# A two-block network on one core: input x loaded in three pieces between the first weight tiles, and the last product block taken by token halves

## The edit

x comes in three pieces of columns (512, 512, 1024), each with both token halves, and the pieces stand between the first three weight tiles on SyncE's queue. The identity and the first 96 columns of the table of vectors are issued on ScalarE's queue; the rest of the table comes with the constants, whose loads share one semaphore. TensorE does four idle products on the identity before the first two transposes and five after them, and takes the other transposes between the first tiles. In the last block of `dn2_2` the first token half is accumulated to its end before the second begins; gate, residual, squares, norm and store are done for each half by itself, the second half's store in four pieces. The table of the square root is loaded in block 1 of that stage instead of near its start.

```diff
+        HOOKS_X = {-1: (0,), 0: (1,), 1: (2, 3), 2: (4, 5), 3: (6, 7)}
+        X_PIECES = (slice(0, 512), slice(512, 1024), slice(1024, D))
+        LAST_0 = ((0, 1024), (1024, 2048))
+        LAST_1 = ((0, 512), (512, 1024), (1024, 1536), (1536, 2048))
+        LAST_0_ACT, LAST_1_ACT = (0,), (1,)
 ...
+                            if p.name == "in1" and isinstance(i, int) and i == 0 and b == 0 and 1 <= t < len(X_PIECES):
+                                x_piece(t)
                             tile(src, p, i, p.main_at(b, t))
 ...
-            load(ca[:, 0:P], t_in["const_a"][:, 0:P], "ident")
-            for t in range(TC):
-                load(h[:, t, :], t_in["x"][t * P:(t + 1) * P, :], f"x{t}")
-            load(vec[:, :], t_in["vec"], "vec")
+            def x_piece(n):
+                cols = X_PIECES[n]
+                load(h[:, :, cols], t_in["x"][:, cols].rearrange("(t p) c -> p t c", p=P), f"x{n}")
+
+            x_piece(0)
 ...
+            def keep_awake(times):
+                for _ in range(times):
+                    pe.matmul(PSA[:, 7, 0:P], ident, ident, start=True, stop=True)
+
+            def by_halves(p, i, b, nblk):
+                pe.wait_ge(acc_free, nblk - 1)
+                for tt in range(TC):
+                    s_ = slice(tt * P, (tt + 1) * P)
+                    for t in range(p.per_block):
+                        wh, wl = weights(p, i, b, t)
 ...
+                            mm = product(PSA[:, p.bank(b) + tt, :], ahi[:, k, s_], alo[:, k, s_], wh[:, c], wl[:, c], k == 0, k == p.k - 1)
+                        if tt:
+                            mm.then_inc(tile_used, 1)
+                    if not tt:
+                        mm.then_inc(B["last_half"], 1)
 ...
             pe.wait_ge(ld["ident"], 16)
-            for t in range(TC):
-                pe.wait_ge(ld[f"x{t}"], 16)
-            transposes(0, range(4))
-            stream(BY["in1"], u0=0, between=rest_of_transposes(BY["in1"], 0))
+            keep_awake(4)
+            transposes(0, (0, 1))
+            keep_awake(5)
+            stream(BY["in1"], u0=0, between={(0, t): lambda t=t: transposes(0, (2 * t + 2, 2 * t + 3)) for t in range(3)})
 ...
+            between = {"in1": {(0, 7): mix_squares}, ..., "dn2_2": {(1, 2): lambda: root_table(2)}}
+            act.dma_start(ca[:, 0:P], t_in["const_a"][:, 0:P]).then_inc(ld["ident"], 16)
+            act.dma_start(vec[:, 0:NV_FIRST], t_in["vec"][:, 0:NV_FIRST]).then_inc(ld["vec"], 16)
 ...
-                    first = {p.lead - 1: lambda: (flush(), root_table(2))}
+                    first = {p.lead - 1: flush}
 ...
+                if p.name == "dn2_2" and nb == p.blocks - 1:
+                    for t in range(TC):
+                        dve.wait_ge(B["last_half"], 1) if t == 0 else dve.wait_ge(tile_used, end)
+                        ch.link(TT(gtmp[:, t, :], PSA[:, b0 + t, :], gtb[:, cols], ALU.mult))
+                        ins = TT(h[:, t, cols], gtmp[:, t, :], h[:, t, cols], ALU.add)
 ...
+                        ch.link(TT(hg[:, t, cols], h[:, t, cols], gfin[:, cols], ALU.mult))
+                        last_norm(t, *((LAST_1, LAST_1_ACT) if t else (LAST_0, LAST_0_ACT)))
```

More of the change, by code:

```diff
@@ L75 @@
 OFF_V, NV = offsets(VEC)
+NV_FIRST = 6 * KD
 class Phase:
@@ L364, in program @@
         a_ready = sem("a_ready")
-        ld = {n: sem("ld_" + n) for n in ("ident", "x0", "x1", "const", "vec", "cb", "lev", "wf", "xc", "ws", "wlr", "gf", "bl", "gh", "c", "gs", "gt", "out")}
+        ld = {n: sem("ld_" + n) for n in ("ident", "x0", "x1", "x2", "vec", "cb", "lev", "xc", "ws", "wlr", "gf", "bl", "gh", "c", "gs", "gt", "out")}
         act_step, dve_step, evac_step = sem("act_step"), sem("dve_step"), sem("evac_step")
@@ L384, in program @@
             "lv_done", "eb_exp", "qb_done", "kt_ready", "kt_exp", "kt_done", "s1_ready", "s1_done", "go_ready", "go_done",
-            "mt_ready", "mt_act", "mt_dve", "mr_exp", "mr_rev", "gc_ready", "gc_done", "mv_ones", "hl_zero", "hl_hi", "hl_lo", "mask_done", "arg_ready", "int_ready",
+            "last_half", "mt_ready", "mt_act", "mt_dve", "mr_exp", "mr_rev", "gc_ready", "gc_done", "mv_ones", "hl_zero", "hl_hi", "hl_lo", "mask_done", "arg_ready", "int_ready",
             "w_act", "qi_done", "ms_ready", "sw_done", "mo_ready", "den_done", "mo_out", "mo_add", "ss_done", "rs_var", "rs_std", "ws_low",
@@ L414, in program @@
         HOOKS = {0: (0,), 1: (1, 2), 2: (3,), 3: (4, 5), 4: (6,), 5: (7,)}
-        LAST = ((0, 0), (0, 1), (1, 0), (1, 1))
+        HOOKS_X = {-1: (0,), 0: (1,), 1: (2, 3), 2: (4, 5), 3: (6, 7)}
[3 more added lines that the diff above has]
+        LAST_0_ACT, LAST_1_ACT = (0,), (1,)
+        LOADED = 16 * 5
         STREAMS = [p for p in PH if isinstance(p, Phase)]
@@ L455, in tp_banks @@
                 return (4, 5, 6, 7, 0, 1, 2, 3)
+            if j == 0:
+                return (2, 3, 4, 5, 6, 7, 2, 3)
             return ((4, 5, 6, 7) if j == 2 else (2, 3, 5, 7)) * 2
@@ L551, in extra @@
                 if p.name == "in1":
-                    load(ca[:, P:], t_in["const_a"][:, P:], "const")
+                    load(ca[:, P:], t_in["const_a"][:, P:], "cb")
                     load(lev_in[:, :], t_in["levels"], "lev")
@@ L555, in extra @@
                     load(cb[:, :], t_in["const_b"], "cb")
-                    load(wf[:, :, :, :], t_in["w_fourier"], "wf")
+                    load(wf[:, :, :, :], t_in["w_fourier"], "cb")
+                    load(vec[:, NV_FIRST:], t_in["vec"][:, NV_FIRST:], "cb")
                     load(colA[:, 4, :], t_in["g_heads"], "gh")
@@ L589, in _ @@
                     stream(p)
[L590 to L593, removed]
+            for t, pieces, on_act in ((0, LAST_0, LAST_0_ACT), (1, LAST_1, LAST_1_ACT)):
+                for n, (c0, c1) in enumerate(pieces):
+                    if n in on_act:
+                        sp.wait_ge(B["fin_act"], t + 1)
+                    else:
+                        sp.wait_ge(B["fin_done"], (len(LAST_0) - len(LAST_0_ACT)) * t + sum(m not in on_act for m in range(n + 1)))
+                    sp.dma_start(out[t * P:(t + 1) * P, c0:c1], h[:, t, c0:c1]).then_inc(ld["out"], 16)
+            sp.wait_ge(ld["out"], 16 * (len(LAST_0) + len(LAST_1)))
         @block.tensor
@@ L657, in narrow_parts @@
                 return {(0, 4): lambda: narrow(x, 0), (0, 6): lambda: narrow(x, 1), (1, 1): lambda: narrow(x, 2)}
+            def keep_awake(times):
[7 more added lines that the diff above has]
+                        wh, wl = weights(p, i, b, t)
+                        for kk in range(2):
+                            k = 2 * t + kk
+                            if k >= p.k:
+                                continue
+                            c = slice(kk * 512, kk * 512 + 512)
+                            mm = product(PSA[:, p.bank(b) + tt, :], ahi[:, k, s_], alo[:, k, s_], wh[:, c], wl[:, c], k == 0, k == p.k - 1)
[3 more added lines that the diff above has]
+                        mm.then_inc(B["last_half"], 1)
             def stream(p, u0=None, a0=None, between={}):
@@ L668, in body @@
                         new = first and b == 0
+                        if p.name == "dn2_2" and b == p.blocks - 1:
+                            by_halves(p, i, b, nblk)
+                            continue
                         for t in range(p.per_block):
@@ L727, in transposes @@
                         pe.wait_ge(B["mo_add"], H)
-                    if n >= 4 and j != 1:
+                    if j == 0 and n >= 6:
+                        pe.wait_ge(u_ready, n - 5)
+                    elif n >= 4 and j > 1:
                         pe.wait_ge(u_ready, 8 * j + n - 3)
+                    if j == 0 and n % 2 == 0 and n < 6:
+                        pe.wait_ge(ld[f"x{n // 2}"], 16)
                     for kk in range(2):
@@ L752, in _ @@
             pe.wait_ge(ld["ident"], 16)
-            for t in range(TC):
-                pe.wait_ge(ld[f"x{t}"], 16)
-            transposes(0, range(4))
-            stream(BY["in1"], u0=0, between=rest_of_transposes(BY["in1"], 0))
-            pe.wait_ge(ld["const"], 16)
-            pe.wait_ge(ld["cb"], 32)
-            pe.wait_ge(ld["wf"], 16)
+            keep_awake(4)
+            transposes(0, (0, 1))
+            keep_awake(5)
+            stream(BY["in1"], u0=0, between={(0, t): lambda t=t: transposes(0, (2 * t + 2, 2 * t + 3)) for t in range(3)})
+            pe.wait_ge(ld["cb"], LOADED)
             pe.wait_ge(acc_free, BY["out1"].blk0)
@@ L1078, in part_square, with last_deviation, last_scaled @@
                    accum_out=part[:, t, nb:nb + 1]).then_inc(sq_part, 1)
+            def last_deviation(t):
+                act.wait_ge(varr, len(SUMMED) + t)
+                AF(stat[:, 6, 2 + t:3 + t], stat[:, 6, t:t + 1], ACT.Sqrt, scale=1.0 / D, bias=cst[:, 63:64]).then_inc(stdd, 1)
+            def last_scaled(t, pieces, on_act):
+                act.wait_ge(B["inv_done"], t + 1)
+                for n in on_act:
```

(66 more changed lines are left out.)

## The program it belongs to

```python
u = rmsnorm(x, norm_mix_g)                       # x: 256 x 2048
proj = u @ w_in                                  # the first weight stream
...                                              # attention, Fourier mix, MLP; second block with two scans
u_gate, u_val = split(h2 @ w_up_2)
y = (silu(conv3x3(u_gate) + conv_b) * u_val) @ w_down_2
h = h + gt2 * y
out = rmsnorm(h, g_final_2)                      # 256 x 2048
```

## The kernel as it stood

| what | value |
| --- | --- |
| time before, median of three | 2446.46 us |
| time of the profiled execution | 2447.49 us |
| its span in the trace | 2445.7 us |
| PE busy | 2386.6 us (98%) |
| DVE busy | 1686.0 us (69%) |
| ACT busy | 1134.6 us (46%) |
| share of PE in the chain that ended last | 93% |
| mean DMA rate, first 30 us | 305 GB/s |
| window 2432.20 to 2445.70 us: PE, DVE, ACT busy | 0.00, 5.43, 5.21 us |

### One profiled run, no edit

How to read it: one execution, slowest core, us unless ns; L and a number is a source line. 1 busy time by engine, 2 the same in 40 slices (tenths; PEclk the granted TensorE clock), 3 DMA queues, 4 the chain that set the end, 5 groups by cost and what they waited for, 6 DMA issues and landing times.

```text
span 2445.7 us, 31233 instructions
## 1 busy us (share of the span) xinstructions
PE 2386.6 (98%) x12012; PEld 2018.7 (83%) x12012; DVE 1686.0 (69%) x2069; ACT 1134.6 (46%) x1403; POOL 0.2 (0%) x4
## 2 busy tenths in 40 slices
PE   8998999999999999999999999899999999999997
PEld 6887888888888888887788887777888888888886
DVE  5435688877877877647467745674788658875785
ACT  5434545445445346544354444363444434443443
POOL 0000000000000000000000000000000000000000
PEclk9999999999999999999999999999999999999999
DMA  8662677877878877549459866045566666666664
GB/s 294 194 193 74 228 258 282 302 281 284 290 276 293 294 277 281 171 144 370 163 181 355 314 191 201 14 122 188 155 189 189 193 210 188 188 193 190 190 186 132
DMA packets 136036, 532.97 MB, mean 218 GB/s; under 512 B 19041, under 2 KB 19169, under 8 KB 122737
## 3 DMA queue, kind: packets, MB, share of 16 engines
q1 hardware_dynamic: 135920, 531.38, 64.4%
HBM read 529.21 MB, written 2.11 MB: 217 GB/s over the span
## 4 chain that ended last, share of the span: by engine, by line
PE 93%; DVE 3%; ACT 1%; issue 1%; DMA 1%; SPq 0%; ACTq 0%; DVEq 0%
PE PSA L705 22%; PE PSA L608 18%; PE PSA L610 18%; PE PSA L609 18%; PE PSA L701 6%; PE PSA L708 6%; DMA raw<-in_w_in 1%; PE PSA L743 1%; PE PSA L926 1%; DVE XX L1964 0%; DVE u L1822 0%; PE PSA L1016 0%; PE PSA L653 0%; PE PSA L888 0%; PE PSA L770 0%
## 5 line engine op out<-in xcount | busy, mean ns | idle before, releaser
L1698 DVE TENSOR_TENSOR wlo<-raw,whi 128x1024 fp32r<-128x1024 f32 x788 | 933.0, 1217 | 397.5 <-ACT whi L1165 396.3
L1165 ACT ACTIVATE whi<-raw 128x1024 fp32r<-128x1024 f32 x788 | 800.3, 1052 | 496.9 <-DMA raw<-in_w_down 182.6
L705 PE MATMUL PSA<-u,whi 128*128 128x512 f32 x2400 | 573.8, 391 | 0.0
L705 PEld LDWEIGHTS PSA<-u,whi 128*128 128x128 f32 x2400 | 440.8, 188 | 85.3 <-DVE u L1822 0.2
L608 PE MATMUL PSA<-whi,u 128*128 128x512 f32 x1088 | 428.2, 394 | 7.6 <-DVE wlo L1698 5.1
L610 PE MATMUL PSA<-whi,u 128*128 128x512 f32 x1088 | 426.1, 392 | 0.0
L609 PE MATMUL PSA<-wlo,u 128*128 128x512 f32 x1088 | 425.8, 391 | 0.0
L608 PE MATMUL PSA<-whi,ahi 128*128 128x512 f32 x856 | 333.4, 389 | 0.0
L609 PE MATMUL PSA<-wlo,ahi 128*128 128x512 f32 x856 | 333.0, 389 | 0.0
L610 PE MATMUL PSA<-whi,alo 128*128 128x512 f32 x856 | 333.0, 389 | 0.0
L608 PEld LDWEIGHTS PSA<-whi,u 128*128 128x128 f32 x1088 | 205.8, 189 | 54.7 <-issue 6.0
(11 more groups left out here) (299 smaller groups left out, 1368.8 us busy)
## 6 DMA issues: line engine op xcount, KB each, us to landing
raw<-in_w_up SPq DMA_DIRECT2D x300, 512.0 KB, 3.7
raw<-in_w_in SPq DMA_DIRECT2D x208, 512.0 KB, 4.3
raw<-in_w_down SPq DMA_DIRECT2D x192, 512.0 KB, 4.2
mod_slot<-in_w_mod_rows SPq DMA_DIRECT2D x90, 1024.0 KB, 6.1
raw<-in_w_out SPq DMA_DIRECT2D x64, 512.0 KB, 3.6
raw<-in_w_down2b SPq DMA_DIRECT2D x20, 512.0 KB, 3.6
raw<-in_w_mod SPq DMA_DIRECT2D x12, 512.0 KB, 4.3
h<-in_x SPq DMA_DIRECT2D x2, 1024.0 KB, 6.2
```

The costliest lines, as they stand in the source:

```text
L705: mm = pe.matmul(both, wh[:, c], u_pair[:, k, :], start=k == 0, stop=k == KD - 1)
L1165: AF(whi[:, n % SLOTS, 0:w], raw[:, n % SLOTS, 0:w], ACT.Copy).then_inc(hi_done, 1)
L1698: TT(wlo[:, n % SLOTS, 0:w], raw[:, n % SLOTS, 0:w], whi[:, n % SLOTS, 0:w], ALU.subtract).then_inc(lo_done, 1)
```

## Expected

TensorE was taken to bound the whole kernel, with 93% of the chain of waits on PE. Start and end savings gave 2446.5 - 5.5 - 6 = 2435; the prediction was 2435.3 us, range 2432 to 2440.

## On the chip

Change in run time: -0.31%.

| | before | after |
| --- | --- | --- |
| median of ten runs, us | 2446.89 | 2439.82 |
| range, us | 2443.26 to 2450.45 | 2435.95 to 2442.03 |
| span of the profiled execution, us | 2445.7 | 2439.8 |
| granted clock of the profiled execution | 0.991 | 0.989 |

The ratio is 0.9969, with a 95% interval of 0.9960 to 0.9977. By the medians the kernel is 7.1 us faster, by the ratio 7.6 (5.6 to 9.8), where 11 were forecast. The profiled execution after is the longest of its ten (2442.03 us), so the two spans, taken alone, show less than the medians.

What follows compares the result with a forecast made beforehand.

Steps and rivals of the forecast that it cites:

- The start: Before the first product: x in smaller pieces lets the first products start earlier; 5.5 us expected to remain saved.
- its first step: At the start: the first product comes near 8.5 us instead of 14.21, after two splits and the first transposes.
- x's first piece: At the start: x's first piece, with pieces of 0.5 MB, estimated at 4 us.
- the first weight tile: At the start: tile 0 estimated at 5.5 us; before, it landed at 11.03 behind 2 MB of x.
- 410 GB/s: Transfer rate the store reaches, assumed for the first loads and for the last 1 MB of store (2.6 us).
- A pause: At tile 2: two transposes taken ahead of each further split give back some of the start's gain.
- The end: Behind the last product: less gate, residual and square work, earlier table load, half the store overlapped; 6 us saved.
- table load of 1.28 us: At the end: the square-root table is loaded earlier, listed among the savings at 1.28 us.
- the addition of one residual: At the end: one residual fewer behind the last product, put at 0.7 us saved.
- The first store of the second half: At the end: put at 2435.5 us; 1 MB then takes 2.6 us and the end falls near 2439.7.
- what is saved should reach the end: Whole kernel: time saved before the first product or behind the last shortens the total, the ring leading only eight tiles.
- The way to a slower kernel: First products: gaps hold 0.43 us pace for some eight tiles, about 17 us over before, near 2452; slower 0.03.

## Afterwards

### Why the prediction was right in its direction and too large in its sum

The forecast was 2435.3 us with a range of 2432 to 2440; the measured 2439.82 lies just inside its upper edge. Of the 11 us forecast 7.1 came by the medians and 7.6 by the ratio, whose interval reaches from 5.6 to 9.8. The main cause of the measured gain is the one forecast, at both ends of the program: with the new end alone the kernel took 2443.07 us, with the new start alone 2444.17, against 2446.95 before; by their ratios this is 4.2 and 3.4 us, and the two ratios multiplied are that of the whole change, 0.9969. TensorE is busy for 98% of the span, so time ahead of its first and behind its last product is time of the kernel.

**The start was put at 5.5 us; the timing of it alone gives 3.4 (1.2 to 5.6), the trace 3.8 at the fifth weight tile.** This is the term that was most oversized, and its first step failed: the first product was forecast near 8.5 us and came at 10.28.
- x's first piece was put at 4 us and the first weight tile at 5.5. In the trace x's piece is issued at 0.74 us and takes 4.6 us to land, so it is there at 5.3, and the weight tile at about 6.8. That is 1.3 of the 1.8 us. The forecast used 410 GB/s, read where the queue was already flowing; at the start of this program the rate passed 300 GB/s only at 3.25 us. Another 0.3 us is that ScalarE reads the first transpose ahead of the first split: with ScalarE and VectorE splitting each tile ahead of the transposes, the first product came at 9.99.
- The four idle products ahead of the first transposes were not costed. They stand between the identity's arrival at 4.13 us and the transposes at 6.20, 0.9 us past the landing of x. In a run without idle products the first product came 0.4 us earlier (9.87 us); there the table of vectors landed only at 6.56 us.
- They bring more than they cost. The forecast left the pace of the first tile out of the sum: before, most of its products followed at 0.43 us, which for 512 columns is 1.2 columns a nanosecond, the lower level of 1.2 GHz, and the tile took 4.6 us (14.21 to 18.85); now it takes 3.0 (10.28 to 13.29) at 0.23 us, near the level of 2.4 GHz. The Trainium skill's page "TensorE: Matmul & The Clock Gate", section "What's actually happening", has the same two levels, the lower one for an array that has been idle; the pace of 0.43 and 0.23 us agrees. Without the nine idle products the whole first tile ran at 0.43 us, the fifth tile started 2.2 us later, and the kernel took 2442.94 us.
- A pause was forecast at tile 2, for transposes ahead of splits. The mechanism was right, and it came two tiles later, as 0.8 us of waiting ahead of the fifth tile. With splits put ahead of transposes that wait vanished, the fifth tile started at 23.90 instead of 25.08 us and the kernel took 2437.59 us.
- The trace's sum at the fifth tile: 3.9 us from the first product, 1.6 from the pace of the first tile, less 0.9 for three groups of transposes of 0.87 us ahead of the fifth tile instead of four of 0.44, less 0.8 for the wait, makes 3.8. That the term is no further off is partly luck: the 1.6 us of pace, which no step of the forecast had, cover most of the 1.8 us by which the first product was late.

**The end was put at 6 us; the trace shows 5.4, the timing of it alone 4.2 (2.0 to 6.4).** No table load of 1.28 us stands behind the last product any more, one gate and one square are fewer there, and 1 MB instead of 2 MB of store follows. One step failed: the addition of one residual, put at 0.7 us, was not saved. The chain of the kernel before holds only one, at 2433.49 us; ScalarE's first square follows it, while VectorE does the second addition beside that square:

```profile
2433.49 0.70 DVE h L1605
2434.22 0.73 ACT junk L1077 x2
2435.03 0.72 ACT junk L1077 x2
```

The sum of the squares' parts, which before ran beside the table load, now costs 0.2 us on the chain (2433.93 to 2434.13). So the first scaled piece comes 3.0 us behind the last product instead of 5.4: 2.4 us saved where the steps add up to 3.3. The first store of the second half still came nearly as forecast, 3.5 us behind the last product against 3.3, and that is luck: its pieces are 512 columns wide instead of 1024, so it is issued 0.5 us after scaling begins instead of 1.2, which the forecast had not counted. From that store to the end it takes 4.7 us where 4.2 were forecast; the four pieces move at 369 to 393 GB/s and not at 410.

The table is loaded once now, at 2384.93 us, and stays. Before, it was loaded at 2375.47 us, the table of the gate's SiLU replaced it at 2379.41, and so it was loaded again at 2435.78. On the load the Trainium skill's page "ScalarE: Activation LUTs", section "What ACT_TABLE_LOAD costs", gives about 1283 ns, with which the trace of before agrees (1.28 us at 2435.78), and a drain of 1380 ns on top, which this trace does not show: ScalarE's last read before the load ended at 2435.76 us, and the square root started at 2437.07, 0.01 behind the load.

**The step that "what is saved should reach the end" held on average, and not in each execution.** In the profiled pair the lead of 3.8 us had shrunk to 0.5 by the last product, while with the new start alone it had grown to 6.7. What differs is how long TensorE runs at the lower level in stretches that the change does not touch, and how long it waits for weight splits behind them: from 225 to 260 us the granted clock was 0.90 before, 0.80 after and 0.95 in the kernel that splits ahead of the transposes, at the same 27.5 us of busy time. The runs show that the gain survives; what decides the length of such a stretch was not tried and stays open.

**The way to a slower kernel** that the forecast named was gaps that hold the first products at 0.43 us for eight tiles, to end near 2452 us. It did not come: with the idle products the pace was 0.23 us from the second product on, and even without them only the first tile was slow.

### What to carry to other kernels

Where one engine is busy from its first product to its last, count what stands before and behind, and cost each step on that chain by its own row, idle products among them; a step that runs beside another engine's work, like the second addition here, saves nothing when it goes; for the first transfer of a program use a row of a first transfer, not the rate of a flowing queue. Idle products paid here because TensorE would have waited for most of their time anyway; whether fewer of them would do was not tried. When one pair of executions is compared, look at the granted clock by stretches before blaming the change for what moved in the middle.

### What was not expected of the hardware

- The same 64 KB of identity landed later from a queue of its own: on ScalarE's queue, beside x on SyncE's, it took 3.4 us from issue to landing, and at the head of SyncE's queue before, 1.9 us. Before, and after:

```profile
ca<-in_const_a SPq DMA_DIRECT2D x1, 64.0 KB, 1.9
```

```profile
ca<-in_const_a ACTq DMA_DIRECT2D x1, 64.0 KB, 3.4
```

The idle products wait for it. Whether the other queue's traffic or the queue itself made it later was not tried.
- In the first microseconds the profile's granted-clock column reads 1.00 while products follow at 0.43 us; there the pace of the products is the better clock.
- One and the same wait of TensorE, 4.4 us at about 235 us, was followed by more or less time at the lower level from one execution to another (0.80 to 0.95 over 35 us). The 6 us of spread among the changed kernel's ten runs go with the clock of the whole, but only one of them was traced, so it is not shown how much of the spread this wait makes.
